# Expert stage of a two-layer decoder trunk: the token table in two fp32r parts in place of three bf16 parts, gathered by 48 fp32r matmuls of 128 columns per block

## The chip, the cores and the metric

One core of one Trainium2 chip runs the whole program in one launch. The metric is the device time of one execution, in microseconds (us), the median over the runs. The engines are named as in the profile: PE is TensorE's matmul part, PEld its weight load, DVE is VectorE, ACT is ScalarE, POOL is GpSimd, SP is SyncE, which issues the DMAs. Each has its own instruction stream, in program order, and they wait for each other through semaphores.

## The reference

Two layers are applied to 320 tokens (256 of a prompt, 64 of eight samples) of width 1024. The change lies in the last part of the second layer, a mixer of 8 experts of which each token takes the best two:

```python
def moe_swiglu(x, wr, br, wg, wu, wd):
    xt = x.reshape(B * T, D)
    logits = xt @ wr + br
    probs = jax.nn.softmax(logits, axis=-1)
    topv, topi = lax.top_k(probs, TOP_K)                       # TOP_K = 2 of N_EXPERTS = 8
    topv = topv / jnp.sum(topv, axis=-1, keepdims=True)
    comb = jnp.sum(jax.nn.one_hot(topi, N_EXPERTS) * topv[..., None], axis=1)
    out = 0
    for e in range(N_EXPERTS):                                 # expert width 1408
        out = out + comb[:, e:e + 1] * ((silu(xt @ wg[e]) * (xt @ wu[e])) @ wd[e])
    return out
```

## The kernel before

Everything is float32 at the interface, and each product is made of three matmuls on fp32r values: an operand is split by ACT into a high part (an fp32r copy) and by DVE or POOL into a low part (value minus high part), and high by high, high by low and low by high are added up in PSUM. In the first 1010 us or so the weights of both layers stream through `raw` and are split by ACT (`high`) and POOL (`low`, `wlo`). The expert stage follows and takes the rest.

**Front of the expert stage.** PE computes the router's logits (48 matmul instructions of 8 columns), turns the normalised activations `bb` from columns to rows (24 transposes of 128 columns, into PSUM banks 2 to 7), and counts tokens per expert. DVE works out, in a chain of some forty small instructions on `route`, how many blocks of 128 token slots there are, which expert each belongs to (`ebi`), the slot of each token (`colpos`) and its weight (`colw`). Between them stands the making of the token table `hn_tok` from the PSUM banks. It holds every token's row in parts whose sum is the float32 value. In the kernel before there are three bf16 parts: ACT copies part 0 (`hn_part`), DVE subtracts it into `rest` (`hn_rest`), ACT copies part 1 from `rest`, and POOL subtracts once more into part 2 (`hn_last`). Rows 64 to 127 of the third token tile are zeroed by a DVE memset (`tok_zero`).

**Blocks.** For each block `b` of 128 slots (9 blocks in the profiled run: eight in a loop with `more`, and the last by itself) DVE makes the selection matrix `sm` by `pick`, 128x128 for each of three token tiles, one where the token stands in the slot. `gather(b)` on PE multiplies table and selection: for each of 8 output tiles, 3 token tiles and every part one matmul, with the table as the loaded weights (128 columns) and `sm` as the 128 streamed columns, into banks 6 and 7. ACT and DVE split the result into `xg_hi` and `xg_lo` (`gathered`, `tokens`). The order on PE in `expert(b)` is written out by hand:

- 8 chunks of gate and up weights, 24 matmuls of 352 columns each (L698 to L700)
- 3 transposes of `wc` (L705) and 11 of `hblk` (L711)
- `gather(b + 1)` (L663), where there is a next block
- 4 chunks of down weights, 33 matmuls of 256 columns each (L726 to L728), with `combine` between them (L685, L686), which adds the block's result to the tokens' rows.

The gather thus stands between the transposes, whose result `hT` ACT and DVE split meanwhile, and the down matmuls that need `hT`. `gather(0)` stands ahead of the loop. SP loads the experts' weights through four slots `mraw`, each freed by the DVE split `mlow`.

Of the kernel before, what the change touches and what calls it, by code (L numbers as in the profile page):

```python
# [18 lines left out]
F32 = mybir.dt.float32  # L19
F32R = mybir.dt.float32r  # L20
BF16 = mybir.dt.bfloat16
I32 = mybir.dt.int32
ALU = mybir.AluOpType
ACT = mybir.ActivationFunctionType
AX = mybir.AxisListType

P = 128
DEPTH = 2
D = 1024
# [30 lines left out]
GW, DW = FE // 4, D // 4  # L60
NBLK = 12
TT = (128, 128, 64)
# [24 lines left out]
def build(nc, stream, ada, moe, cols_d, cst_d, wrg_d, x_d, rc_d, cc_d, y_o, h_o, rc_o, cc_o):  # L87
    with ExitStack() as ctx:
        def sem(name):
            return ctx.enter_context(nc.semaphore(name))  # L90

        at = [16512]

        def place(name, shape, dt, offset=None):
            size = 2 if dt == BF16 else 4
            for n in shape[1:]:
                size *= n
            if offset is None:
                offset = at[0]
                at[0] += (size + 31) // 32 * 32  # L100
            return nc.alloc_sbuf_tensor_at(name, shape, dt, offset=offset)
# [8 lines left out]
        csil = place("csil", [P, NT, 32], F32)  # L110
        small = place("small", [P, 8, DEPTH, NT], F32)
        mod = [place(f"mod{l}", [P, 48, NSEQ], F32) for l in range(DEPTH)]
        modrow = place("modrow", [P, 512], F32)
        std = place("std", [P, T], F32)
        rstd = place("rstd", [P, T], F32)
        mean = place("mean", [P, T], F32)
# [46 lines left out]

        mraw = place("mraw", [P, MRAW, MCH], F32, o_ring)
        o_s = o_ring + MRAW * MCH * 4
        o_m = o_s + 3456
        mhi = place("mhi", [P, MSPL, MCH], F32R, o_m)
        mlo = place("mlo", [P, MSPL, MCH], F32R, o_m + MSPL * MCH * 4)
        o_h = o_m + 2 * MSPL * MCH * 4
        assert o_h <= o_a  # L170
        o_tok = o_h + 5632 + 2816 + 4096
        hn_tok = place("hn_tok", [P, 3, 3, D], BF16, o_tok)
        assert o_tok + 18432 <= 229344
        acc = place("acc", [P, NT, T], F32, o_xn)
        route = place("route", [P, 2560], F32, o_xn)
        xg_hi = place("xg_hi", [P, NT, P], F32R, o_xn + 10240)
# [1 line left out]
        hT_hi = place("hT_hi", [P, NFE, P], F32R, o_tmp)  # L178
        hT_lo = place("hT_lo", [P, NFE, P], F32R, o_tmp + 5632)
        hblk = place("hblk", [P, FE], F32, o_h)  # L180
        gsil = place("gsil", [P, 2, GW], F32, o_h + 5632)
        y_hi = place("y_hi", [P, D], F32R, o_h + 5632 + 2816)
        y_lo = place("y_lo", [P, D], F32R, o_h)
        rest = place("rest", [P, 3, D], F32, o_h)
        sm = place("sm", [P, 3, P], BF16, o_s)
        wc = place("wc", [P, 3, P], F32, o_s + 1536)
        turned = place("turned", [P, T], F32R, o_xn + 10240 + 8192)
        colpos = place("colpos", [P, 3, NBLK], F32, o_s + 3072)
        colw = place("colw", [P, 3, NBLK], F32, o_s + 3072 + 160)
        wslot = place("wslot", [P, 1], F32, o_s + 3072 + 320)  # L190
        assert o_s + 3072 + 352 <= o_m

        ps = [ctx.enter_context(nc.psum_tensor(f"ps{i}", [P, 512], F32)) for i in range(8)]

# [60 lines left out]
        m_lo = sem("m_lo")  # L255
        hn_part = sem("hn_part")
        hn_rest = sem("hn_rest")
        hn_last = sem("hn_last")
        tok_zero = sem("tok_zero")
        acc_zero = sem("acc_zero")  # L260
        m_done = sem("m_done")
# [197 lines left out]
        @block.gpsimd  # L459
        def _(e):  # L460
            e.memset(ones[:], 1.0).then_inc(const_ready, 1)
            e.memset(eps[:], EPS).then_inc(const_ready, 1)
            e.memset(csil[:], 0.0).then_inc(const_ready, 1)

            def low(n):
                e.wait_ge(hi_ready, n + 1)
                e.tensor_tensor(wlo[:, n % RR, :], raw[:, n % RR, :], whi[:, n % HR, :].bitcast(F32), ALU.subtract  # L467
                                ).then_inc(lo_ready, 1)

            def pads():  # L470

                e.memset(upad[:, :, 0:PC], 0.0).then_inc(pad_ready, 1)
                e.memset(xrw[:, :, 0:PR], 0.0).then_inc(pad_ready, 1)

            e.wait_ge(ada_rows, NA)
            pads()
            for n in range(C_LAYER[1] + HR):
                low(n)
            e.wait_ge(chunk_done, C_LAYER[1])
            pads()  # L480
            for n in range(C_LAYER[1] + HR, NCHUNK):
                low(n)


            for t, m in enumerate(TT):
                e.wait_ge(hn_part, 6 + t + 1)
                e.tensor_tensor(hn_tok[0:m, 2, t, :], rest[0:m, t, :], hn_tok[0:m, 1, t, :], ALU.subtract
                                ).then_inc(hn_last, 1)
            e.wait_ge(routed, 1)
            e.memset(acc[:], 0.0).then_inc(acc_zero, 1)  # L490

# [2 lines left out]
        def _(e):  # L494
# [154 lines left out]
            for t in range(4):  # L649

                for u in range(3 if t == 0 else t):
                    w = ones[:] if t == 0 or u < t - 1 else ct("tri", P)
                    mm = e.matmul(ps[1][:, t * NE:(t + 1) * NE], w, sel[:, u * NE:(u + 1) * NE], start=u == 0,
                                  stop=u == (2 if t == 0 else t - 1))
            mm.then_inc(r_pe, 1)

            def gather(b):

                e.wait_ge(s_ready, b + 1)
                for i in range(NT):  # L660
                    for t in range(3):
                        for part in range(3):
                            mm = e.matmul(ps[6 + i // 4][:, (i % 4) * P:(i % 4 + 1) * P],  # L663
                                          hn_tok[:, part, t, i * P:(i + 1) * P], sm[:, t, :],
                                          start=t + part == 0, stop=t + part == 4)
                mm.then_inc(g_done, 1)

            e.wait_ge(routed, 1)
            last = e.value_load(nbi[0:1, 1:2], min_val=NE - 1, max_val=NBLK - 1)
            e.wait_ge(hn_part, 9)  # L670
            e.wait_ge(hn_last, 3)
            e.wait_ge(tok_zero, 1)
            gather(0)

            def expert(b, more):
# [39 lines left out]
                if more:  # L715
                    gather(b + 1)
# [30 lines left out]
        def _(e):  # L747
# [225 lines left out]
            for t, m in enumerate(TT):  # L973
                for h in range(2):
                    e.activation(hn_tok[0:m, 0, t, h * 512:(h + 1) * 512], ps[2 + 2 * t + h][0:m, :], ACT.Copy
                                 ).then_inc(hn_part, 1)
            for t, m in enumerate(TT):
                e.wait_ge(hn_rest, 2 * t + 2)
                e.activation(hn_tok[0:m, 1, t, :], rest[0:m, t, :], ACT.Copy).then_inc(hn_part, 1)
            e.wait_ge(routed, 1)  # L980
            last = e.value_load(nbi[0:1, 1:2], min_val=NE - 1, max_val=NBLK - 1)

# [41 lines left out]
        def _(e):  # L1024
# [8 lines left out]
            def low(n, out, hi, src):  # L1033
                return e.tensor_tensor(out, src, hi.bitcast(F32), ALU.subtract)  # L1034
# [273 lines left out]
            for t, m in enumerate(TT):  # L1308
                for h in range(2):
                    e.wait_ge(hn_part, 2 * t + h + 1)  # L1310
                    e.tensor_tensor(rest[0:m, t, h * 512:(h + 1) * 512], ps[2 + 2 * t + h][0:m, :],
                                    hn_tok[0:m, 0, t, h * 512:(h + 1) * 512], ALU.subtract).then_inc(hn_rest, 1)
            e.memset(hn_tok[64:P, :, 2, :], 0.0).then_inc(tok_zero, 1)

            e.wait_ge(r_pe, 3)
            link(e.tensor_copy(R(R_N, 32), ps[1][:, 0:32]))
# [211 lines left out]
```

## Time and profile before

| what | value |
|---|---|
| median of 3 runs | 1578.36 us (1573.98 to 1583.43) |
| profiled execution, its own time | 1581.09 us |
| its span, first to last instruction | 1579.3 us |
| PE busy | 1422.0 us, 90% of the span |
| DVE, ACT, POOL busy | 1047.2, 787.5, 543.4 us |
| DMA | 327 MB, 62.6% of sixteen engines' span |
| mean granted TensorE clock | 0.949 of 2.4 GHz |

The table is for the whole program, which has stages with different limits. The expert stage alone runs from about 1012 us to the end. A granted clock of 1.00 is 2.4 GHz and one of 0.50 is 1.2 GHz.

### The profile page before, as it was taken

To read this page: it belongs to the slowest core of one execution; us is meant where nothing else is said; L and a number is where in the kernel's file an instruction comes from. 1 tells how busy PE (TensorE), PEld (TensorE's weight loads), DVE (VectorE), ACT (ScalarE), POOL (GpSimd) and SP (SyncE) were. 2 spreads that over 40 slices of the span, in tenths; PEclk is the share of its full clock that TensorE was granted. 3 is DMA by queue.
4 is the path that set the end of the run, shared out by engine and by line. 5 is a ranking of instruction groups with operands and counts; after the bars stand their busy time and mean duration, and the time that the engine had idled before them with its cause. 6 is when DMAs were issued, how large, how long until landed. Compare 5 with 4: busy or idle time off the path is not lost.

```text
span 1579.3 us, 24550 instructions
## 1 busy us (share of the span) xinstructions
PE 1422.0 (90%) x9748; PEld 1347.2 (85%) x9748; DVE 1047.2 (66%) x1465; ACT 787.5 (50%) x940; POOL 543.4 (34%) x225
## 2 busy tenths in 40 slices
PE   5799888987999999969986998859999999999996
PEld 2798878887888889969886988749999999999995
DVE  2689977493211111069999558467988898898886
ACT  2545643535333333354563353526666766676672
POOL 0555456454455556536564745220000000000000
PEclk8899998998999999989999999869999999999998
DMA  9766395434777754354339433426888878888880
GB/s 372 184 257 214 94 95 176 136 109 158 264 274 275 280 174 147 120 112 151 113 118 111 149 96 119 166 104 257 312 310 311 339 289 302 329 309 308 309 317 34
DMA packets 103774, 327.45 MB, mean 207 GB/s; under 512 B 58000, under 2 KB 59408, under 8 KB 86416
## 3 DMA queue, kind: packets, MB, share of 16 engines
q1 hardware_dynamic: 103696, 326.37, 62.6%
q8 instruction: 54, 0.88, 0.2%
q14 instruction: 24, 0.20, 0.1%
HBM read 322.52 MB, written 3.82 MB: 207 GB/s over the span
## 4 chain that ended last, share of the span: by engine, by line
PE 76%; DVE 14%; ACT 4%; POOL 2%; DMA 2%; issue 1%; DVEq 0%; SPq 0%; ACTq 0%
PE ps L497 13%; PE ps L498 12%; PE ps L499 12%; PE ps L698 6%; PE ps L700 6%; PE ps L699 6%; PE ps L726 3%; PE ps L522 3%; PE ps L728 3%; PE ps L727 3%; PE ps L663 2%; PE ps L538 2%; POOL wlo L467 2%; DMA raw<-in_stream 2%; PE ps L530 1%; DVE ps L1141 1%
## 5 line engine op out<-in xcount | busy, mean ns | idle before, releaser
L467 POOL TENSOR_TENSOR wlo<-raw,whi 128x1024 fp32r<-128x1024 f32 x210 | 533.6, 2545 | 427.2 <-ACT whi L760 427.2
L497 PE MATMUL ps<-xn_hi,whi 128*128 128x320 f32 x1248 | 401.4, 322 | 49.1 <-DVE xn_lo L1034 41.4
L498 PE MATMUL ps<-xn_lo,whi 128*128 128x320 f32 x1248 | 391.5, 314 | 0.0
L499 PE MATMUL ps<-xn_hi,wlo 128*128 128x320 f32 x1248 | 391.1, 313 | 0.0
L1034 DVE TENSOR_TENSOR mlo<-mraw,mhi 128x2816 fp32r<-128x2816 f32 x108 | 332.6, 3087 | 31.9 <-ACT mhi L964 31.6
L497 PEld LDWEIGHTS ps<-xn_hi,whi 128*128 128x128 f32 x1248 | 240.0, 192 | 70.0 <-issue 40.6
L964 ACT ACTIVATE mhi<-mraw 128x2816 fp32r<-128x2816 f32 x108 | 275.8, 2555 | 31.6 <-PE ps L700 31.6
L760 ACT ACTIVATE whi<-raw 128x1024 fp32r<-128x1024 f32 x210 | 220.6, 1052 | 84.0 <-PE ps L499 47.2
L498 PEld LDWEIGHTS ps<-xn_lo,whi 128*128 128x128 f32 x1248 | 240.0, 192 | 1.4
L499 PEld LDWEIGHTS ps<-xn_hi,wlo 128*128 128x128 f32 x1248 | 239.7, 192 | 0.0
L1141 DVE SCALAR_TENSOR_TENSOR ps<-win,cols,ps 128x320 f32<-128x320 f32 x464 | 224.0, 546 | 2.0
L698 PE MATMUL ps<-mhi,xg_hi 128*128 128x352 f32 x576 | 187.3, 325 | 2.6 <-DVE xg_lo L1034 2.6
L700 PE MATMUL ps<-mhi,xg_lo 128*128 128x352 f32 x576 | 186.1, 323 | 0.0
L699 PE MATMUL ps<-mlo,xg_hi 128*128 128x352 f32 x576 | 185.6, 322 | 0.0
L803 ACT ACTIVATE tmp<-ps 128x320 f32<-128x320 f32 x92 | 40.3, 438 | 242.1 <-PE ps L499 242.1
L1250 DVE TENSOR_TENSOR tmp<-tmp 128x320 f32<-128x320 f32 x22 | 10.8, 493 | 163.2 <-ACT tmp L803 163.2
L726 PE MATMUL ps<-mhi,hT_hi 128*128 128x256 f32 x396 | 113.5, 287 | 2.8 <-DVE hT_lo L1034 2.8
L497 PE MATMUL ps<-q_hi,whi 128*128 128x320 f32 x256 | 83.0, 324 | 34.9 <-POOL wlo L467 32.1
L728 PE MATMUL ps<-mhi,hT_lo 128*128 128x256 f32 x396 | 112.8, 285 | 0.0
L727 PE MATMUL ps<-mlo,hT_hi 128*128 128x256 f32 x396 | 112.7, 285 | 0.0
L698 PEld LDWEIGHTS ps<-mhi,xg_hi 128*128 128x128 f32 x576 | 108.5, 188 | 3.6 <-issue 2.7
L699 PEld LDWEIGHTS ps<-mlo,xg_hi 128*128 128x128 f32 x576 | 109.0, 189 | 0.0
(218 smaller groups left out, 2171.4 us busy)
## 6 DMA issues: line engine op xcount, KB each, us to landing
mraw<-in_moe SPq DMA_DIRECT2D x108, 1408.0 KB, 7.0
raw<-in_stream SPq DMA_DIRECT2D x210, 512.0 KB, 3.7
ada<-in_ada SPq DMA_DIRECT2D x24, 2048.0 KB, 8.3
out_cc<-upad SPq DMA_DIRECT2D x18, 120.0 KB, 13.6
wrg<-in_wrg SPq DMA_DIRECT2D x2, 1024.0 KB, 15.7
upad<-in_cc SPq DMA_DIRECT2D x16, 120.0 KB, 3.3
x<-in_x SPq DMA_DIRECT2D x1, 1280.0 KB, 8.0
out_y<-bb SPq DMA_DIRECT2D x8, 160.0 KB, 1.9
```

What stands on the lines that cost most here:

```text
L467: e.tensor_tensor(wlo[:, n % RR, :], raw[:, n % RR, :], whi[:, n % HR, :].bitcast(F32), ALU.subtract).then_inc(lo_ready, 1)
L497: e.matmul(out, w[0], x2[0], start=start, stop=False)
L498: e.matmul(out, w[0], x2[1], start=False, stop=False)
L499: return e.matmul(out, w[1], x2[0], start=False, stop=stop)
L698: e.matmul(ps[bank][:, 0:GW], xg_hi[:, k, :], wh, start=k == 0, stop=False)
L699: e.matmul(ps[bank][:, 0:GW], xg_hi[:, k, :], wl, start=False, stop=False)
L700: mm = e.matmul(ps[bank][:, 0:GW], xg_lo[:, k, :], wh, start=False, stop=k == NT - 1)
L726: e.matmul(out, hT_hi[:, f, :], wh, start=f == 0, stop=False)
L760: e.activation(whi[:, n % HR, :], raw[:, n % RR, :], ACT.Copy).then_inc(hi_ready, 1)
L964: e.activation(mhi[:, s % MSPL, :], mraw[:, s % MRAW, :], ACT.Copy).then_inc(m_hi, 1)
L1034: return e.tensor_tensor(out, src, hi.bitcast(F32), ALU.subtract)
L1141: e.scalar_tensor_tensor(out=part if k < KC - 1 else seg40(v[:, i, :]), in0=src, scalar=col("ccw", l, k * NT + i), in1=part, op0=ALU.mult, ...
```

## The change

The table becomes two parts, both fp32r: ACT makes the high part as before but as fp32r, and DVE writes the remainder straight into the table as the low part. The copy on ACT and the subtraction on POOL are gone, and with them `rest` and `hn_last`. The selection matrix is fp32r too. The gather loses a third of its matmuls, 72 to 48, and each is now of fp32r operands, 128 loaded and 128 streamed columns. The memset covers two parts of four bytes in place of three of two bytes. Some small buffers move to other addresses to make room: `gsil` onto `std`, `wc`, `colpos`, `colw` and `wslot` onto `modrow`.

```diff
-        o_tok = o_h + 5632 + 2816 + 4096
-        hn_tok = place("hn_tok", [P, 3, 3, D], BF16, o_tok)
+        o_tok = o_h + 5632 + 4096
+        hn_tok = place("hn_tok", [P, 2, 3, D], F32R, o_tok)
...
-        rest = place("rest", [P, 3, D], F32, o_h)
-        sm = place("sm", [P, 3, P], BF16, o_s)
-        wc = place("wc", [P, 3, P], F32, o_s + 1536)
+        sm = place("sm", [P, 3, P], F32R, o_s)
+        wc = place("wc", [P, 3, P], F32, o_row)
...
@@ gpsimd
-            for t, m in enumerate(TT):
-                e.wait_ge(hn_part, 6 + t + 1)
-                e.tensor_tensor(hn_tok[0:m, 2, t, :], rest[0:m, t, :], hn_tok[0:m, 1, t, :], ALU.subtract
-                                ).then_inc(hn_last, 1)
...
@@ tensor
-                        for part in range(3):
+                        for part in range(2):
                             mm = e.matmul(ps[6 + i // 4][:, (i % 4) * P:(i % 4 + 1) * P],
                                           hn_tok[:, part, t, i * P:(i + 1) * P], sm[:, t, :],
-                                          start=t + part == 0, stop=t + part == 4)
+                                          start=t + part == 0, stop=t + part == 3)
...
-            e.wait_ge(hn_part, 9)
-            e.wait_ge(hn_last, 3)
+            e.wait_ge(hn_part, 6)
+            e.wait_ge(hn_rest, 6)
...
@@ scalar
-            for t, m in enumerate(TT):
-                e.wait_ge(hn_rest, 2 * t + 2)
-                e.activation(hn_tok[0:m, 1, t, :], rest[0:m, t, :], ACT.Copy).then_inc(hn_part, 1)
...
@@ vector
-                    e.tensor_tensor(rest[0:m, t, h * 512:(h + 1) * 512], ps[2 + 2 * t + h][0:m, :],
-                                    hn_tok[0:m, 0, t, h * 512:(h + 1) * 512], ALU.subtract).then_inc(hn_rest, 1)
-            e.memset(hn_tok[64:P, :, 2, :], 0.0).then_inc(tok_zero, 1)
+                    low(1, hn_tok[0:m, 1, t, h * 512:(h + 1) * 512], hn_tok[0:m, 0, t, h * 512:(h + 1) * 512],
+                        ps[2 + 2 * t + h][0:m, :]).then_inc(hn_rest, 1)
+            e.memset(hn_tok[64:P, :, 2, :].bitcast(F32), 0.0).then_inc(tok_zero, 1)
```

The order of the instructions on PE at the front of the expert stage, before (L639 router, L644 transposes, L653 counts, L663 gather, L698 the first expert matmul):

```order
5118 L653 MATMUL ps<-route,cst 128x8
5119 L653 MATMUL ps<-route,ones 128x8 x2
5120 L653 MATMUL ps<-route,cst 128x8
5121 L669 TENSOR_LOAD nbi
5122 L669 ISA x2
5123 L663 MATMUL ps<-sm,hn_tok 128x128 x72
5124 L740 UNCONDITIONAL_BRANCH
5125 L740 ISA
5126 L678 ISA
5127 L698 MATMUL ps<-mhi,xg_hi 128x352
```

And of the changed kernel, whose line numbers are smaller by five here:

```order
5120 L648 MATMUL ps<-route,cst 128x8
5121 L664 TENSOR_LOAD nbi
5122 L664 ISA x2
5123 L658 MATMUL ps<-sm,hn_tok 128x128 x48
5124 L735 UNCONDITIONAL_BRANCH
```

The gather stands at the same place, with 48 matmuls. On POOL the last instructions of its stream were these:

```order
15 L467 TENSOR_TENSOR wlo<-raw,whi 128x1024 x69
16 L487 TENSOR_TENSOR hn_tok<-rest,hn_tok 128x1024 x2
17 L487 TENSOR_TENSOR hn_tok<-rest,hn_tok 64x1024
18 L490 MEMSET acc 128x2560
19 L88 UNCONDITIONAL_BRANCH
```

In the changed kernel rows 16 and 17 are gone, and the memset of `acc` follows the last weight split. On DVE, around the table, the changed kernel has:

```order
557 L1026 TENSOR_TENSOR hn_tok<-ps,hn_tok 128x512 x4
558 L1026 TENSOR_TENSOR hn_tok<-ps,hn_tok 64x512 x2
559 L1305 MEMSET hn_tok 64x2x1024
560 L1308 COPY route<-ps 128x32
561 L1309 TENSOR_SCALAR route<-route 128x8
562 L1310 TENSOR_SCALAR route<-route 128x8
```

Before, rows 557 and 558 wrote `rest`, and the memset was of 64x3x512 words; the order is the same.

## Rows read from the trace of the kernel before

**Rows 1.** The page, part 1: span; engine, busy us, share, instructions

```profile
span 1579.3 us, 24550 instructions
...
PE 1422.0 (90%) x9748; PEld 1347.2 (85%) x9748; DVE 1047.2 (66%) x1465; ACT 787.5 (50%) x940; POOL 543.4 (34%) x225
```

**Rows 2.** Chain that ended last, around the gather of two blocks: start us, us, what

```profile
1149.21 0.33 PE ps L705 x3
1149.54 1.20 PE ps L711 x11
1150.74 4.02 PE ps L663 x72
...
1172.94 0.41 PE ps L685
...
1205.94 4.02 PE ps L663 x72
```

**Rows 3.** Waits, all engines, 1060 to 1550 us: total us, times, longest

```profile
PE ps L685 <- DVE y_lo L1382: 4.6, 8, 0.6
...
PE ps L726 <- DVE hT_lo L1034: 2.8, 1, 2.8
```

**Rows 4.** Chain that ended last, front of the expert stage: start us, us, what

```profile
1035.85 3.67 DVE rest L1311 x6
...
1039.90 1.34 DVE hn_tok L1313
1041.49 1.06 DVE route L1317
1042.57 2.05 DVE route L1318
...
1051.29 0.69 DVE sm L1360 x3
...
1053.18 5.45 PE ps L663 x72
```

**Rows 5.** Weight loads by form: busy us, mean ns of one, idle before

```profile
L726 PEld LDWEIGHTS ps<-mhi,hT_hi 128*128 128x128 f32 x396 | 75.6, 191 | 3.0 <-DVE hT_lo L1034 3.0
...
L663 PEld LDWEIGHTS ps<-sm,hn_tok 128*128 128x128 bf16 x648 | 38.1, 100 | 14.6 <-issue 14.5
...
L530 PEld LDWEIGHTS ps<-cst,modrow 128*128 128x128 f32 x192 | 26.4, 208 | 12.5 <-ACT modrow L766 12.5
```

**Rows 6.** Timeline of PE at one `turn`: eight matmuls of 9 columns

```profile
579.86 0.95 PE L530 MATMUL ps<-cst,modrow 128*128 128x9 f32 x8
```

**Rows 7.** The instructions of L530 alone: ns min/median/max

```profile
L530 PE MATMUL ps<-cst,modrow x112: 172/257/257, 404.4 to 580.6; 128*128 128x9 f32 x112
```

**Rows 8.** Timeline of PE in a down chunk: 12 matmuls from first to last

```profile
1170.07 0.28 PE L728 MATMUL ps<-mhi,hT_lo 128*128 128x256 f32 x1
...
1171.50 0.28 PE L728 MATMUL ps<-mhi,hT_lo 128*128 128x256 f32 x1
```

**Rows 9.** Stretches of PE: length, busy (instructions), granted clock, DMA share, GB/s

```profile
1019.40:1028.20 8.80, 8.75 (x49) 0.50 0.68 254
1053.20:1055.80 2.60, 2.60 (x26) 0.50 0.00 0
1055.90:1058.60 2.70, 2.70 (x48) 1.00 0.00 0
...
1062.70:1066.00 3.30, 3.30 (x13) 0.50 0.02 5
...
1066.10:1536.00 469.90, 465.34 (x3579) 1.00 0.81 309
```

**Rows 10.** Timeline of all engines, front of the expert stage

```profile
1038.31 6.27 POOL L487 TENSOR_TENSOR hn_tok<-rest,hn_tok 128x1024 bf16<-128x1024 f32 x3 [37.63 <-ACT hn_tok L979]
...
1045.94 0.17 DVE L1327 TENSOR_SCALAR route<-route 128x8 f32<-128x8 f32 x1
```

**Rows 11.** Chain that ended last, a norm's sums: start us, us, what

```profile
1007.33 4.32 PE ps L538 x16
```

More of the change, by code:

```diff
@@ L112, in build @@
         mod = [place(f"mod{l}", [P, 48, NSEQ], F32) for l in range(DEPTH)]
+        o_row = at[0]
         modrow = place("modrow", [P, 512], F32)
+        o_std = at[0]
         std = place("std", [P, T], F32)
@@ L165, in build @@
         o_s = o_ring + MRAW * MCH * 4
-        o_m = o_s + 3456
+        o_m = o_s + 1536
         mhi = place("mhi", [P, MSPL, MCH], F32R, o_m)
@@ L170, in build @@
         assert o_h <= o_a
-        o_tok = o_h + 5632 + 2816 + 4096
-        hn_tok = place("hn_tok", [P, 3, 3, D], BF16, o_tok)
-        assert o_tok + 18432 <= 229344
+        o_tok = o_h + 5632 + 4096
+        hn_tok = place("hn_tok", [P, 2, 3, D], F32R, o_tok)
+        assert o_tok + 24576 <= 229344
         acc = place("acc", [P, NT, T], F32, o_xn)
@@ L180, in build @@
         hblk = place("hblk", [P, FE], F32, o_h)
-        gsil = place("gsil", [P, 2, GW], F32, o_h + 5632)
-        y_hi = place("y_hi", [P, D], F32R, o_h + 5632 + 2816)
+        gsil = place("gsil", [P, 2, GW], F32, o_std)
+        y_hi = place("y_hi", [P, D], F32R, o_h + 5632)
         y_lo = place("y_lo", [P, D], F32R, o_h)
-        rest = place("rest", [P, 3, D], F32, o_h)
-        sm = place("sm", [P, 3, P], BF16, o_s)
-        wc = place("wc", [P, 3, P], F32, o_s + 1536)
+        sm = place("sm", [P, 3, P], F32R, o_s)
+        wc = place("wc", [P, 3, P], F32, o_row)
         turned = place("turned", [P, T], F32R, o_xn + 10240 + 8192)
[L188 to L191, printed above, removed]
+        colpos = place("colpos", [P, 3, NBLK], F32, o_row + 1536)
+        colw = place("colw", [P, 3, NBLK], F32, o_row + 1536 + 160)
+        wslot = place("wslot", [P, 1], F32, o_row + 1536 + 320)
         ps = [ctx.enter_context(nc.psum_tensor(f"ps{i}", [P, 512], F32)) for i in range(8)]
@@ L257, in build @@
         hn_rest = sem("hn_rest")
-        hn_last = sem("hn_last")
         tok_zero = sem("tok_zero")
```

## The prediction

> **What bounds the kernel now.** I read the page first: PE is busy for 1422.0 us of 1579.3 [rows 1], but that is a mean over stages, so I went to the chain that ended last in the expert stage. It is PE nearly all the way. Around a gather it goes through the transposes, the 72 gather matmuls in 4.02 us, and on into the down matmuls with no gap between them, and a block later the same stands there 55.20 us on [rows 2]. The waits say the same: from 1060 to 1550 us PE waits for DVE 8 times at the block's end (0.6 us at most, for the last `y_lo`), and once for `hT_lo`, which is in the last block, where no gather stands between transposes and down matmuls [rows 3]. So in the eight blocks with `more` the gather is bare: what it grows by, the block grows by. The split of `hT` needs some cover there (2.8 us of wait where there is none), and a gather that gets longer keeps it.
>
> The front is another matter. There DVE is the chain: `rest`, the memset of the table's empty rows, the small `route` instructions and `pick`, and then PE with `gather(0)` for 5.45 us [rows 4]. Two of the small instructions are strange: L1317 and L1318, on 8 columns, took 1.06 and 2.05 us, where an instruction of the same kind and size took 0.17 a little later [rows 10].
>
> **The change, part by part.**
>
> *The gather of a running block.* Before: 72 in 4.02 us, 55.8 ns each [rows 2]. No row shows fp32r with 128 streamed columns, so I bound it.
>
> From below: a matmul whose stream is too short to hide its load shows the load's own rate. L530 loads 128 columns of four bytes and streams 9. Eight of them take 0.95 us [rows 6], and the last of them 0.172 [rows 7], so (0.95 - 0.172)/7 = 0.111 us from one to the next. That this load resembles that of fp32r I read from the durations: 208 ns in the mean for L530, those at the low clock among them, and 191 for the fp32r load of L726, but 100 for the bf16 load of L663 [rows 5]. So I take a load of four-byte weights as one that occupies PE about 111 ns, twice the 55.8 of a whole bf16 matmul. From above: L728 of one round to L728 four rounds later is 1.43 us for 12 fp32r matmuls of 256 columns, 119 ns each [rows 8]; the same load with half the stream cannot cost more, if it is made in one pass. Between 111 and 119 I take the middle, 115: the lower end has the nearer length of stream, the upper one the nearer type. 48 x 0.115 = 5.52 us, so +1.50 a block, and 8 blocks give +12.0 us; the ends are +1.31 (+10.5) and +1.69 (+13.5).
>
> Here a rule speaks against the change in another amount. The Trainium skill, "TensorE: Matmul & The Clock Gate", section "Back-to-back issue gap", gives about 81 ns per load-and-matmul pair in a sustained stream at 128 columns. By it, as an estimate, 48 would take 3.9 us and the block would not change; but 72 would take 5.8, and this trace has 4.02. The row decides.
>
> *The first gather.* It starts at the 1.2 GHz level and rose to 2.4 GHz after 2.6 us in which bf16 matmuls streamed without a pause [rows 9]. In the changed kernel half of PE's time goes to loads. The trace has one long stretch of that kind: the router's 48 matmuls of 8 columns, 8.8 us in which PE counts as busy for 8.75, and the clock stayed at 0.50 throughout [rows 9]. Their loads had even less stream beside them, so it is no proof. In that stretch 32 loads were of 128 columns and 16 of 64, so that one of 128 cost 8.75/40 = 0.219 us, twice the 111 ns. If the clock stays low, the gather takes 48 x 0.219 = 10.5 us, +5.1 against 5.45. If it rises after 2.6 us as before, 12 matmuls go at 0.219 and 36 at 0.115: 6.8 us, +1.3. I take +5.1, since a bound load leaves each matmul's stream at half of the time only, and keep +1.3 as the other end. Block 0 then starts at the low clock. Before, it had 3.3 us at the low clock too, a little after its start [rows 9], so I count nothing for it, and up to +1.5 in the range.
>
> *The front on DVE.* L487's three instructions on POOL cover 1038.31 to 1044.58, about 2.1 us each, so they end near 1040.4, 1042.5 and 1044.6 [rows 10]. The memset ends at 1041.24, L1317 at 1042.55 and L1318 at 1044.62 [rows 4]: each of the last two ends when an instruction of POOL does. I read it as DVE held until POOL lets go. Without POOL they take 0.17 as L1327 does: 1.06 + 2.05 - 0.34 = -2.8 us. The memset, 1.34 for 1536 words, would have lost about 0.5 to the same hold and 0.84 to its words; with 2048 words that is 1.1, -0.2. If it wasn't held, it grows by a third, +0.45. The six subtractions (3.67 us) have the same input and the same width and write four bytes as before: 0. `sm` in four bytes: 0.69 us for three, 0 to +0.2 once; in the running blocks it is made long before it is needed and is nobody's wait.
>
> *The removed copies* on ACT (L979) save nothing more: the gather also waits for `pick`, which comes 8 us later. DMAs are unchanged, and the new addresses cost nothing that the rows show.
>
> **Sum.** +12.0 + 5.1 - 3.0 = +14.1 us. On the profiled execution that is 1581.09 + 14.1 = 1595.2. That execution lies 2.7 us above the median of the runs, 1578.36, and the median is what the result will be compared with: **1592.5 us**, +0.9%. The likeliest case's own range: low end 10.5 + 1.3 - 3.0 = +8.8, high end 13.5 + 5.1 + 1.5 - 2.1 = +18.0; with some 4 us for the runs' own scatter, 1583 to 1600.
>
> **The rivals.**
>
> *The loads hide (faster).* If the fp32r load ran beside the stream as the bf16 one does, a matmul would cost 55.8 ns: 48 take 2.68 us, -1.34 a block, -10.7 for eight. The first gather, with 26 in 2.7 us as before [rows 9] and 22 at 0.056, takes 3.9, -1.5; with the front -3.0, that is -15.2, 1563.2 us. It decides at 4.02/48 = 84 ns: below that the blocks gain. For it: loads and matmuls of the 256-column kind do overlap, 191 ns of load in 119 of spacing. Against it: the 111 ns of L530 with nothing to stream. The Trainium skill's section "Weight-path perf modes — Fast Weight Load (FWL) and DoubleRow" on the same TensorE page says that 128 weights of any type but FP32 load fast; if fp32r counted as such, this would be the case. The rows have its load at 191, beside 100 for bf16. Chance 0.10, of which 0.06 comes out faster and 0.04 (around 84 ns, or a little below) within 0.5%.
>
> *Short fp32r matmuls are made in several passes.* The norm's float32 sums take 16 instructions for 8 calls of 320 columns, 4.32 us [rows 11], 0.54 us a call, 1.69 ns a column. At that price 128 columns cost 0.216: 48 take 10.4 us, +6.3 a block, +50.7; the first gather would stream all the time and its clock rise as before, 6 matmuls at twice the price in 2.6 us and 42 at 0.216, 11.7 us, +6.2. With the front that is +53.9, 1632.3 us. For it: nothing here is fp32r under 256 columns. Against it: 256, 320 and 352 columns are all single passes. Chance 0.08.
>
> *The clock falls in every gather.* Between 1066.1 and 1536 us it is 1.00 throughout [rows 9], with gathers that stream at the full rate. Eight stretches of 5.5 us half filled with loads could drop it. The following 3.3 us at half speed lose 1.65 each [rows 9]: +13.2 on top, 1605.7 us. Against it: the load-bound stretches of L530 leave the clock alone, but they are under 1 us. Chance 0.05.
>
> *The likeliest* has 0.77.
>
> **How the numbers follow.** This kernel's measurement tells about 0.5%, 7.9 us, from no change. The likeliest case's +8.8 to +18.0 lies above that, but its low end and the scatter of the runs (1573.98 to 1583.43) touch it: 0.68 slower, 0.09 same. Slower: 0.68 + 0.08 + 0.05 = 0.81. Same: 0.09 + 0.04 = 0.13. Faster: 0.06. The range takes the likeliest case from its low end less scatter, 1582, up to the falling clock with a little above, 1608: 0.77 + 0.05, 0.82 in all; several passes and hidden loads are left out.
>
> **What would show it.** In the profile after: the gather of a running block at 5.3 to 5.7 us, each start 111 to 119 ns after the last, its load rows at about 190 ns; the period of a block longer by just that; no new wait of PE ahead of the down matmuls. The first gather at 10 us with clock 0.50, or 6.7 with a rise. L1309 and L1310 at 0.17 us, the memset near 1.1. The prediction is wrong in its main term if the gather takes under 4.0 us (loads hide) or over 10 (passes), and in its side term if the two small instructions stay at 1 and 2 us without POOL, so that something else held them.

## The result and the profile after

The changed kernel takes 1590.33 us (median of 10 runs, 1584.37 to 1594.95) against 1578.06 for the kernel before (10 runs): +12.3 us, a ratio of 1.0079 with a 95% interval of 1.0062 to 1.0095. Forecast were 1592.5 us and +14.1. The page of the changed kernel begins:

```profile
span 1588.2 us, 24112 instructions
...
PE 1435.8 (90%) x9532; PEld 1360.3 (86%) x9532; DVE 1046.5 (66%) x1465; ACT 784.0 (49%) x937; POOL 537.9 (34%) x222
```

PE has 216 matmuls fewer (9 gathers, 24 each) and is busy 13.8 us longer, its weight load PEld 13.1 us. DVE, ACT and POOL are all busy for less: ACT has the three copies fewer, POOL its three subtractions. The chain that ended last, at the front of the expert stage and around two gathers (start us, us, what), answers to [rows 2, 4]:

```profile
1031.65 3.67 DVE hn_tok L1026 x6
...
1035.80 1.76 DVE hn_tok L1305
...
1037.82 0.18 DVE route L1309
1038.03 0.18 DVE route L1310
...
1044.88 0.69 DVE sm L1352 x3
...
1046.74 10.48 PE ps L658 x48
...
1151.03 5.31 PE ps L658 x48
1156.34 0.17 PE ps L721
...
1207.71 5.31 PE ps L658 x48
```

The gather of a running block (one of the eight inside the loop) takes 5.31 us for 48 matmuls, 111 ns each, where 72 took 4.02. Blocks are 56.6 us apart in the mean, against 55.4 before. The first gather takes 10.48 us, twice a running one. L1309 and L1310, which stood at 1.06 and 2.05 us as L1317 and L1318, are down to 0.18; the memset has grown to 1.76. The loads of the running gathers (instructions of L658 from 1090 to 1550 us: ns min/median/max) and PE's stretches (length, busy (instructions), granted clock, DMA share, GB/s):

```profile
L658 PEld LDWEIGHTS ps<-sm,hn_tok x384: 190/192/192, 1094.2 to 1495.5; 128*128 128x128 f32 x192
```

```profile
1046.70:1057.20 10.50, 10.46 (x48) 0.50 0.00 0
1059.80:1064.80 5.00, 5.00 (x17) 0.50 0.01 3
...
1067.00:1549.00 482.00, 475.30 (x3393) 1.00 0.80 302
```

A load lasts 192 ns, as the median one of L530 did before, and unlike the 100 of bf16. The clock was 1.2 GHz through the whole first gather and the first 5 us of the experts, and 2.4 GHz in all running blocks, gathers included.

**Where the time went**, profile against profile, each cut at the same instructions:

| stretch | before | after | difference |
|---|---|---|---|
| last norm's sums (L538, now L533) to the first gather | 45.85 | 43.62 | -2.2 |
| first gather | 5.45 | 10.48 | +5.0 |
| first gate and up stage, to the `wc` transposes | 32.4 | 33.1 | +0.7 |
| from there to the end of the span | 485.7 | 495.3 | +9.6 |

Between the first gather and the first gate and up stage lie 2.6 us in both kernels. The sum is +13.1 us for the expert stage, of which 8 gathers at +1.29 make +10.3. The two spans differ by 8.9 us only, because the norm's sums began 4.2 us sooner in this profile (1003.12 in place of 1007.33), in stages whose instructions are the same; the runs of either kernel scatter over 10 us.

### The profile page after: what moved, and what is told of

Same layout as the page of the kernel before. It is cut to its first block, busy times and chain, and to the rows that moved or that the text cites. A ratio compares the mean times of both kernels' runs of the same rounds, so it can differ in the third digit from the quotient of the medians.

```text
span 1588.2 us, 24112 instructions
## 1 busy us (share of the span) xinstructions
PE 1435.8 (90%) x9532; PEld 1360.3 (86%) x9532; DVE 1046.5 (66%) x1465; ACT 784.0 (49%) x937; POOL 537.9 (34%) x222
## 4 chain that ended last, share of the span: by engine, by line
PE 75%; DVE 14%; ACT 4%; DMA 2%; POOL 2%; issue 1%; SPq 1%; DVEq 0%; ACTq 0%
PE ps L492 12%; PE ps L494 12%; PE ps L493 12%; PE ps L693 6%; PE ps L694 6%; PE ps L695 6%; PE ps L658 3%; PE ps L517 3%; PE ps L721 3%; PE ps L723 3%; PE ps L722 3%; PE ps L533 2%; POOL wlo L466 2%; DMA raw<-in_stream 1%; PE ps L525 1%
## 6 DMA issues: line engine op xcount, KB each, us to landing
out_cc<-upad SPq DMA_DIRECT2D x18, 120.0 KB, 13.1
```

## The experiments

Two questions were open after the result. Is it the load of four-byte weights that makes 111 ns, or the streamed columns, or the count? And what set the clock of the first gather? A third, on the front, is what held DVE. Each kernel was measured beside the kernel before anew, whose median then was 1582.12, 1579.33 or 1577.36 us; ratios are to that one.

**Count and type.** From the kernel before, in L663's loop, and POOL's subtraction removed:

```diff
-                        for part in range(3):
+                        for part in range(2):
...
-                                          start=t + part == 0, stop=t + part == 4)
+                                          start=t + part == 0, stop=t + part == 3)
```

> The kernel before, with the third bf16 part left out of the gather and its subtraction on POOL with it, so the token rows are a little coarser: 48 bf16 matmuls in place of 72, the same count as in the changed kernel. If the changed kernel's gather is slow because each matmul waits for the load of four-byte weights (111 ns measured), 48 bf16 ones take 48 x 55.8 ns = 2.7 us in a running block, half of the changed kernel's 5.31. Over the kernel before: 8 x -1.34 = -10.7 for the blocks, about -1.5 for the first gather, -2.8 for the two DVE instructions that POOL held: -15.0 us, a ratio of 0.990. If instead the count or something around the gather sets its time (the rival: the four-byte type has no part in it), the gather stands near 5.3 us here too and the kernel comes out slower than before, by 8 us or more.

Measured: 1570.84 us beside 1582.12, ratio 0.9932 (0.9913 to 0.995), so 7.9 to 13.8 us faster, not 15. In the chain that ended last, behind the gather:

```profile
1144.84 1.07 ACT hT_hi L999 x2
1145.92 0.69 DVE hT_lo L1029
...
1146.65 0.39 PE ps L721
```

The chain no longer runs through the gather. The gather is over before `hT` has been split, and the down matmuls start 2.94 us after the gather's first instead of 2.7: the cover that the split needed is gone, 0.25 us a block. Its first gather gained next to nothing (5.29 us in the chain against 5.45), for it ran wholly at 1.2 GHz, where the one of the kernel before had risen to 2.4 GHz after 2.6 us:

```profile
1047.60:1052.70 5.10, 5.10 (x48) 0.50 0.00 0
```

So my -15 was too much by 2.0 for the split's cover and 1.3 for the first gather. The main point stands: in a running block 48 bf16 matmuls start 55.8 ns apart and would be done in 2.7 us, half of what 48 fp32r ones take. Count doesn't set it; type does.

**Stream or load.** Three kernels change the number of streamed columns and leave the loads. In the widened ones tile `i` (but not the first of each bank) streams `sm` twice, into its own place and its left neighbour's, in an order in which the neighbour then overwrites it:

```diff
-                for i in range(NT):
+                for i in (3, 2, 1, 0, 7, 6, 5, 4):
...
+                                out = ps[6 + i // 4][:, (r - 1) * P:(r + 1) * P].rearrange("p (a s) -> p a s", a=2)
+                                mv = sm[:, t, :].unsqueeze(1).broadcast_to([P, 2, P])
```

> The changed kernel with 36 of the 48 gather matmuls streaming the selection matrix twice, 256 columns (the second copy is overwritten by the next tile, the loads and the result are the same). Load-bound theory: 256 columns stream in about the time of the load, so the 36 cost 119 ns as the down matmuls do, in place of 111: the gather of a running block takes 5.6 us in place of 5.31, and a block 56.9 in place of 56.6. Rival, the time goes by the streamed columns (short fp32r matmuls run at some 0.87 ns a column): 36 more halves of 0.111 us, 9.3 us in all.

> The kernel before with the same widening, 54 of its 72 bf16 gather matmuls at 256 streamed columns. The bf16 loads are hidden, so here the stream sets the time, and each widened one should cost 53 ns more: 54 x 0.109 + 18 x 0.056 = 6.9 us in place of 4.02, eight times +2.9. If doubling the stream costs as little here as in the fp32r kernel, the load-bound reading of the contrast falls.

In the third the streamed operand is `sm[:, t, 0:64]`:

> The changed kernel with only the first 64 columns of the selection matrix streamed, so that half of each block's slots is left out of the gather (four matmuls ahead of the first gather give their places a value). Load-bound theory: nothing changes, 111 ns from one to the next and 5.3 to 5.4 us for a running block's gather, the blocks 56.6 us apart. Rival, time goes by streamed columns: 2.7 us and blocks 2.7 us shorter.

The gather in the chain that ended last, of the widened fp32r kernel and of the widened bf16 kernel:

```profile
1155.92 5.59 PE ps L664 x48
```

```profile
1161.85 6.90 PE ps L669 x72
```

36 widened fp32r matmuls cost 0.28 us more together, 8 ns each; 54 widened bf16 ones cost 2.88 us more, 53 ns each. Both are as expected. The two kernels took 1596.82 and 1611.32 us, a single run each; the traces decide here. At half the columns the loads of fp32r are as long as ever, in the stretch of one gather at the high clock:

```profile
L658 PEld LDWEIGHTS ps<-sm,hn_tok x40: 190/192/192, 1333.5 to 1337.9; 128*128 128x128 f32 x40
```

Forty from 1333.5 to 1337.9 are about 112 ns from one to the next. So 64, 128 and 256 streamed columns cost about 112, 111 and 119 ns, and up to twice the 128 columns the stream is nearly free.

That leaves one more reading: a fixed price of any four-byte matmul, whatever it loads. No experiment changed the load alone, but the router in the kernel before has both cases. Its matmuls stream 8 columns throughout, at 1.2 GHz, and load first 128 columns, then 64 (float32, not fp32r):

```profile
L639 PEld LDWEIGHTS ps<-cols,bb x31: 288/333/337, 1019.4 to 1025.8; 128*128 128x128 f32 x31
...
L639 PEld LDWEIGHTS ps<-cols,bb x16: 182/227/231, 1026.3 to 1027.9; 128*64 128x64 f32 x16
```

The first 31 start 0.213 us apart, the last 16 0.107 us: half the loaded columns, half the time. It is the load that sets it.

But the half-stream kernel didn't stand at 56.6 us a block. It took 1610.28 us, 20 more than the changed kernel, and its blocks are 58 us apart and more. (It is a single run, and one without half of the gathered slots; the other instructions of a block are the same.) Here is what I had not expected, in PE's stretches around two of its gathers, the second and the fifth running one:

```profile
1154.62:1157.60 2.98, 2.98 (x30) 1.00 0.88 374
1157.70:1167.80 10.10, 10.10 (x49) 0.50 0.43 152
...
1333.60:1338.50 4.90, 4.90 (x47) 1.00 0.89 345
1338.60:1341.90 3.30, 3.30 (x17) 0.50 0.74 300
```

The clock fell in each of the eight running gathers, 3.0 to 5.0 us after its start. From the fourth on it fell near the end, and some 3.4 us went at half speed, 1.7 us lost a block; behind the first three the low stretch lasted 6.8 to 10.2 us. That is the rival "the clock falls in every gather" to the letter, one step of streamed columns away from the kernel for which I gave it 0.05.

**The first gather's clock.** `gather(0)` three times over, then twice with idle matmuls ahead of it:

```diff
+            def keep_warm(n):
+                for k in range(n):
+                    e.matmul(ps[0][:, 0:T], ones[:], x[:, k % NT, :], start=True, stop=True)
+
+            keep_warm(18)
             e.wait_ge(routed, 1)
...
             gather(0)
+            keep_warm(4)
```

> The changed kernel with gather(0) made three times over, 144 matmuls into the same banks, the last pass giving the same result. My theory: a stretch in which loads keep PE busy and the stream fills half of it does not raise the clock, however long: all three passes at 1.2 GHz, 3 x 10.3 = 31 us, the first matmul of an expert at the low clock after it. Rival: the clock was only late and rises in the course of the stretch: the second and third pass at 5.3 us, 21 us or less in all.

> The changed kernel with 12 idle matmuls (float32, 320 columns, into a bank that is free) on PE while it waits for the first selection matrix, and 4 more behind the first gather. If the first gather's 10.5 us are the low clock's and nothing else, it now takes 5.3 us, and the first gate and up stage starts at the high clock, 30.7 us in place of 33.0: together -7 us over the changed kernel, so a ratio of 1.0035 to the kernel before (1.0079 now). Rival: a load-bound gather lets the clock fall by itself, also when it starts high; then at most 1 or 2 us are gained.

> The changed kernel with 18 idle matmuls ahead of the first gather, so that they end within 1 us of its start (the 12 of the run before ended 3.9 us ahead of it, the clock fell 1.1 us into the gather and it took 9.3 us). If the clock holds through a load-bound gather once it is high: first gather 5.3 us, first gate and up stage 30.7 us, 7 us less than the changed kernel, a ratio of about 1.003 to before. Rival: a load-bound gather lets it fall, the gather ends at the low clock in 7 to 9 us; then 2 to 4 us less.

The first, in the chain that ended last and in PE's stretches:

```profile
1053.46 30.96 PE ps L658 x144
```

```profile
1053.50:1063.50 10.00, 10.00 (x47) 0.50 0.00 0
...
1073.50:1084.00 10.50, 10.50 (x52) 0.50 0.00 0
```

31 us without a pause, and the clock never rose (1617.01 us, a single run). The widened fp32r kernel has the same 48 loads, with twice the stream beside 36 of them, and in its one trace the clock did rise, 5.0 us after the first gather's start:

```profile
1053.97:1058.90 4.93, 4.93 (x23) 0.50 0.00 0
1059.00:1061.90 2.90, 2.90 (x26) 1.00 0.00 0
```

With 12 idle matmuls, which ended 3.9 us ahead of the gather, the gather began at 2.4 GHz, but the clock fell after 1 us and stayed down to its end; ratio 1.0076 (1.0052 to 1.01), where I had expected 1.0035:

```profile
1047.92:1048.90 0.98, 0.98 (x9) 1.00 0.00 0
1049.00:1057.00 8.00, 8.00 (x40) 0.50 0.01 2
```

That left it open whether the pause or the load-bound gather itself had pulled it down. With 18, which end 0.6 us ahead:

```profile
1036.00:1041.00 5.00, 4.70 (x18) 1.00 0.00 0
1041.35:1046.50 5.15, 5.15 (x46) 1.00 0.01 3
...
1049.50:1080.00 30.50, 30.50 (x191) 1.00 0.61 228
```

It stays high through the gather and after; the ratio to the kernel before is 1.0045 (1.0027 to 1.0064), with the forecast 1.003 inside. The gather is the same in both and began at 2.4 GHz in both, so what stood ahead of it decided. The two kernels differ in the pause (3.9 and 0.6 us) and in the number of idle matmuls (12 and 18), and each has one trace; the pause is the likelier cause, but it was not changed alone. But for that early fall, this stream of instructions left the clock where it found it: at 1.2 GHz for 31 us, at 2.4 GHz in this gather and in eight running ones.

**What held DVE.** The changed kernel with work put back on POOL, and the kernel before with tensor comparisons in place of the scalar ones:

```diff
+            e.wait_ge(hn_rest, 4)
+            for t in range(3):
+                e.tensor_tensor(y_hi[:], x[:, 0:4, 0:256], x[:, 4:8, 0:256], ALU.subtract).then_inc(pool_c, 1)
+                e.wait_ge(pool_c, t + 1)
```

```diff
-            link(e.tensor_scalar(R(R_T, 8), R(R_N, 8), float(P), None, ALU.is_gt))
+            link(e.tensor_tensor(R(R_T, 8), R(R_N, 8), over(1), ALU.is_gt))
```

> The changed kernel with three subtractions of 1024 words put back on POOL at about the place where the kernel before had them (once four of the six table halves are made), on data that nobody uses. My theory, that DVE's small scalar comparisons are held until an instruction of POOL ends: L1309 and L1310, 0.17 us each in the changed kernel, take about 2.8 us together again, and the first gather starts 2.5 us later. Rival (they were slow for another reason, such as the table's three-part layout or ACT's copies): both stay at 0.17 us.

> The kernel before, with the two held scalar comparisons (128x8) written as comparisons of two tensors, against constants that stand in SBUF, and nothing else changed on POOL. If it is the kind of the DVE instruction that lets POOL hold it, both take about 0.2 us and the first gather starts 2.8 us sooner after the table's subtractions. If DVE is held by POOL whatever the instruction, they take 1 and 2 us as before.

The timeline of the first:

```profile
1035.97 7.20 POOL L487 TENSOR_TENSOR y_hi<-x 128x1024 fp32r<-128x1024 f32 x3 [37.74 <-DVE hn_tok L1031]
...
1037.57 1.76 DVE L1310 MEMSET hn_tok<- 64x2048 f32 x1 [0.48 <-issue]
...
1039.59 1.18 DVE L1314 TENSOR_SCALAR route<-route 128x8 f32<-128x8 f32 x1
1040.80 0.17 DVE L1315 TENSOR_SCALAR route<-route 128x8 f32<-128x8 f32 x1
1041.01 2.19 DVE L1316 TENSOR_TENSOR route<-route 128x8 f32<-128x8 f32 x1
```

and of the second:

```profile
1034.95 6.28 POOL L487 TENSOR_TENSOR hn_tok<-rest,hn_tok 128x1024 bf16<-128x1024 f32 x3 [37.64 <-ACT hn_tok L979]
...
1038.14 1.04 DVE L1318 TENSOR_TENSOR route<-route,cst 128x8 f32<-128x8 f32 x1
1039.21 2.04 DVE L1319 TENSOR_TENSOR route<-route,cst 128x8 f32<-128x8 f32 x1
```

A third witness is the kernel with two bf16 parts of the first experiment. There POOL's subtractions are gone, while ACT's copies and the table's layout are as before, and the comparison takes 0.17 us:

```profile
1037.17 1.34 DVE L1308 MEMSET hn_tok<- 64x1536 uint32 x1 [0.38 <-issue]
...
1038.77 0.17 DVE L1312 TENSOR_SCALAR route<-route 128x8 f32<-128x8 f32 x1
```

With work put back on POOL, two instructions of DVE are held again, 3.4 us together; it is POOL, and not the table's layout or ACT. And the kind of the instruction doesn't matter: a tensor comparison is held as a scalar one is, and one scalar instruction (L1315) slipped through between two of POOL's. The memset isn't held: in the changed kernel it takes 1.76 us with POOL at work and without, and in the kernel before 1.34 us with and without. The two kernels took 1594.57 and 1579.28 us, a single run each, within the scatter of the changed kernel and of the kernel before; the traces decide here, not the times.

**Versions that should beat both.** The kernel before, with 20 and 4 idle matmuls, and the empty rows zeroed on ACT in place of DVE; and the same with two bf16 parts and 15 idle ones. (A version with the zeroing on POOL and 12 idle matmuls was written too; there is no measurement of it.)

```diff
-            e.memset(hn_tok[64:P, :, 2, :], 0.0).then_inc(tok_zero, 1)
...
+            for part in range(3):
+                e.activation(hn_tok[64:P, part, 2, :].rearrange("p (a s) -> p a s", a=4), x[64:P, 0:4, 0:256],
+                             ACT.Copy, scale=0.0).then_inc(tok_zero, 1)
```

> A version that should beat both, with the whole result: the kernel before (three bf16 parts) with 20 idle matmuls on PE ahead of the first gather and 4 behind it, and the zeroing of the table's empty rows on ACT behind its copies in place of DVE. 1.34 us less in the chain on DVE, 1.4 for the first gather at 4.0 us, 1.5 for the first gate and up stage at 30.8: -4.2 us, a ratio of 0.9973. If the idle matmuls run past the selection matrix, up to 1 us of it is lost.

> The version with two bf16 parts (the third, about a 2^-17th of the values, is left out of the table), with 15 idle matmuls ahead of the first gather, 4 behind it, and the zeroing on ACT: 4 us less than that version's ratio of 0.9932 gave, so 0.9905. The wait for hT_lo behind the shorter gather, about 0.25 us a block, stays.

The first took 1571.37 us (12 runs) beside 1577.36, ratio 0.9971 (0.9953 to 0.9988). Its first gather took 4.2 us and its first gate and up stage 31.0, near the 4.0 and 30.8 expected, but the 1.34 us of the memset did not come out of the chain:

```profile
1027.02 3.67 DVE rest L1320 x6
1030.82 0.82 DVE route L1325
1031.67 2.05 DVE route L1326
1033.74 2.06 DVE route L1327
```

With the memset out of the way DVE only meets POOL sooner, and three instructions are held in place of two. From the first subtraction to the end of the hold it is 8.8 us here and in the kernel before [rows 4]. The memset had been hidden under the hold. That the ratio met the forecast 0.9973 all the same is partly luck, as the interval is over 5 us wide. The second took 1556.41 us (6 runs), ratio 0.9883 (0.9863 to 0.9904): 21 us faster than the kernel before, with a coarser table, where a ratio of 0.9905, 15 us, was forecast; what gave the rest was not looked into. It is the best of all that was run; whoever needs the third part has the first.

## Why the prediction was right

*What bounds the blocks*: right. PE is bare around the gather, and what each of eight grew by, 1.29 us, is in the block: from one gather to the next it is 55.4 us before and 56.6 after in the mean, +1.2, and the 0.1 or so that is missing came back in another stage, as told below.

*The gather of a running block*: right in mechanism, a little high in size. I bounded it by 111 and 119 ns and took 115; it is 111, the lower bound, which came from the load with almost nothing to stream. Term +12.0, measured +10.3. But my arithmetic for that bound was wrong and came out right by luck. I took off 0.172 us as the duration of the last of L530's eight matmuls. It is that of the first; the last took 0.257. PE's timeline of before, by starts:

```profile
579.86 0.17 PE L530 MATMUL ps<-cst,modrow 128*128 128x9 f32 x1
...
579.89 0.48 PE L530 MATMUL ps<-cst,modrow 128*128 128x9 f32 x3
...
580.56 0.26 PE L530 MATMUL ps<-cst,modrow 128*128 128x9 f32 x1
```

(0.95 - 0.257)/7 is 0.099. That mean is too low, because the second starts only 0.03 us behind the first; from the second at 579.89 to the eighth at 580.56 it is 0.67/6 = 0.112 us a step, the figure that I should have read. The widened kernel shows why the upper one didn't apply: 119 ns belong to 256 columns, where stream and load are of about one length.

*The first gather*: right, +5.1 forecast, +5.0 measured. The clock stayed at the low level, as in 31 us of the same. That it rose in the widened kernel, with more stream beside the same loads, fits the reason given. But +5.0 holds for this one profile of the kernel before. When the clock rises there varies: in the kernel with tensor comparisons, whose gather is the same 72 bf16 matmuls, it rose 5.7 us after the start in place of 2.6, and against that gather the term would be +3.6:

```profile
1049.80 6.88 PE ps L663 x72
```

*The first stage of block 0*: counted as nothing with up to +1.5; it was +0.7.

*The front*: the hold by POOL was read rightly, 2.8 us for the two comparisons. The memset was wrong. I read 0.5 us of its 1.34 as hold, and forecast 1.1 us; it took 1.76, 0.86 ns a word, as 1.34 for 1536 words are 0.87. Term -3.0, measured -2.2, which is the other end that I had kept and not taken.

*What no term had*: before, the gate and up stage took 30.6 us in some blocks and 30.8 or 31.0 in others; after, 30.6 in all running ones. PE's timeline of before at the start and end of two such stages:

```profile
1118.00 0.43 PE L698 MATMUL ps<-mhi,xg_hi 128*128 128x352 f32 x1
...
1149.05 0.27 PE L705 MATMUL ps<-cst,wc 128*128 128x128 f32 x1
...
1173.64 0.42 PE L698 MATMUL ps<-mhi,xg_hi 128*128 128x352 f32 x1
...
1204.25 0.27 PE L705 MATMUL ps<-cst,wc 128*128 128x128 f32 x1
```

These are 31.05 and 30.61 us for the same 192 matmuls. After, the first of the two stages, from 1118.73 to 1149.34, took 30.61 as well. Over the eight stages behind the first this gives back 1.4 us.

The terms corrected, +10.3 + 5.0 + 0.7 - 2.2 - 1.4 = +12.4, leave 0.7 of the profile's +13.1. Some 0.3 of it is at the gathers' ends: from the first `wc` transpose to the first down matmul it is 5.52 us before and 6.84 after, +1.32 and not +1.29 a block. About 0.4 is in the stages of down matmuls, 152.5 us before and 152.9 after for eight; its cause is open. The runs' +12.3 agrees, but their interval runs from 9.8 to 15.0 us, so it can't vouch for tenths.

*The rivals.* Hidden loads: excluded by 111 ns and by the half stream, which saved nothing. Several passes: excluded, since 48 took 5.31 us and not 10.4. The falling clock: not in this kernel, but real at half its stream, so its 0.05 was chosen with too little thought for how near it lay. The Trainium skill's figure of about 81 ns for a pair at 128 columns ("TensorE: Matmul & The Clock Gate", "Back-to-back issue gap") fits neither type here: bf16 runs at 55.8 and fp32r at 111.

## What to carry to other kernels

Fewer matmuls are not less time when each one loads its own weights: with 64 or 128 streamed columns an fp32r matmul cost its load here, 111 ns, with 256 it cost 119, and three bf16 ones of 128 columns (167 ns) beat two fp32r ones (222). Before costing an untried shape, look for the row with the same load and the least stream; that was the figure that held. Read the step in it from start to start, not from a sum of durations. And look for what a busy stretch on PE does to the clock: the fp32r gather counts as busy throughout, and yet it didn't bring the clock up in 31 us, and with half its stream it lost the clock in every block.

## What the runs showed that was not expected

- At 64 streamed columns beside each load the clock fell in every running gather, after 3.0 to 5.0 us; at 128 columns it held through gathers of 5.3 us. Half the stream saved nothing and cost 20 us over the kernel (one run).
- The same 48 instructions left the clock low where it was low (three times over, 31 us) and high where it was high, but for the gather behind a pause of 3.9 us, in which it fell after 1 us.
- The 352-column fp32r stage runs at one of a few fixed rates for its whole length (30.6 us, 30.8 or 31.0). In the traces with an fp32r gather of 64 or 128 columns it was the fastest one in 41 of 42 such stages, in the kernel before in 2 of 7. What sets it stays open; no experiment was made on it.
- While POOL subtracts, a DVE instruction on 8 columns may last until POOL's instruction ends, 2 us, be it a scalar comparison or an operation on two tensors, while a memset or a copy from PSUM beside it isn't held (1.76 and 0.19 us).
